# Output projections by seven block products in place of eight in a two-layer attention and expert kernel

### What is the reference?

```python
def diff_sparse_mixer(xn, w_in, w_out, ...):      # layer 0
    ...
    y = outs.transpose(1, 0, 2, 3).reshape(bsz, s_len, AB_OUT)
    return y @ w_out

def chunk_band_mixer(xn, w_in, w_out, rel_table):  # layer 1
    ...
    y = outs.transpose(1, 0, 2, 3, 4).reshape(bsz, s_len, C_HEADS * HEAD_DIM)
    return y @ w_out

def reference(x, ...):
    h = x
    for l in range(DEPTH):
        xn = rms_norm(h, ln_mix[l])
        h = h + (diff_sparse_mixer(...) if l % 2 == 0 else chunk_band_mixer(...))
        xn = rms_norm(h, ln_ffn[l])
        h = h + hier_moe(xn, ...)
    return rms_norm(h, ln_final)
```

### What does the change do?

In both layers y and w_out are cut into two by two blocks (128 tokens by 512 inputs; 512 inputs by 512 columns), and the product is formed by Strassen's scheme in seven block products of four matmuls each. VectorE makes four sums of the head outputs and one of the weight sums, GpSimd the other three weight sums; two of them stand in the two spare places, whose expert chunks are loaded after the products 7 and 6 have read them. VectorE adds the seven products into h with nine additions, the first over all of h, some over a whole token tile. The places of w_out come free after the fifth, seventh and eighth signal of the projection. In the second tile the turned copies by VectorE and ScalarE swap their halves.

```diff
-OUT_BANK = (6, 7, 4, 5)
+OUT_BANK = {1: 7, 7: 6, 4: 2, 6: 3, 5: 5, 2: 4, 3: 3}
+OUT_SUMS, OUT_ADDS = 5, 9
...
+        head_diff, head_last = (xn[:, t, 512:1024].rearrange("p (k n) -> p k n", k=4) for t in range(NT))
+        head_sum, head_sum2 = (xT[:, 4 + 2 * j:6 + 2 * j].rearrange("p a (b n) -> p (a b) n", b=2) for j in range(2))
+        out_t3, out_t2 = (spare_places[:, j].rearrange("p (k n) -> p k n", k=4) for j in range(SPARE))
+        def heads(l, i, j):
+            t, k0 = 1 - i, OUT_ORDER[l][4 * j]
+            src = qkC[:, k0:k0 + 4] if l else qB[:, 0:4] if k0 >= 4 else xT[:, 0:4]
+            return src[:, :, t * P:(t + 1) * P]
+        def out_block(l, i, j):
+            c = OUT_ORDER[l][4 * i] // KPC
+            return wo[:, c:c + 2, :, 512 * j:512 * j + 512].rearrange("p c k n -> p (c k) n")
+        def freed_by(l, c):
+            half = int(c * KPC not in OUT_ORDER[l][0:4])
+            return 7 + c % 2 if half else 5
...
-                for c in range(OUT_CHUNKS + ONCE - SPARE, OUT_CHUNKS + ONCE):
-                    chunk(l, KEPT, KEPT, c)
...
-                for m in range(OUT_CHUNKS):
-                    sp.wait_ge(s_od[l], 3 + m + 1)
+                sp.wait_ge(s_od[l], 2)
+                sp.wait_ge(s_osum, 3 * l + 2)
+                chunk(l, KEPT, KEPT, OUT_CHUNKS + ONCE - 2)
+                sp.wait_ge(s_od[l], 4)
+                chunk(l, KEPT, KEPT, OUT_CHUNKS + ONCE - 1)
+                for m in sorted(range(OUT_CHUNKS), key=lambda c: freed_by(l, c)):
+                    sp.wait_ge(s_od[l], freed_by(l, m))
                     chunk(l, 1, 1, m)
...
+            def out_weight_sums(l):
+                for c in range(OUT_CHUNKS):
+                    pool.wait_ge(s_place[l][CHUNKS + c], 16)
+                b11, b12, b22 = out_block(l, 0, 0), out_block(l, 0, 1), out_block(l, 1, 1)
+                pool.tensor_tensor(out_t3, b22, b12, ALU.subtract).then_inc(s_osum, 1)
+                pool.wait_ge(s_osum, 3 * l + 1)
+                pool.tensor_tensor(out_t2, out_t3, b11, ALU.add).then_inc(s_osum, 1)
+                pool.tensor_tensor(b12, b12, b11, ALU.subtract).then_inc(s_osum, 1)
...
-            def residual(l, q):
-                t, n = q // 2, q % 2
-                dve.wait_ge(s_od[l], q + 1 if q < 3 else 3 + OUT_CHUNKS)
-                dve.tensor_tensor(h[:, t, 512 * n:512 * n + 512], PS[:, OUT_BANK[q]], h[:, t, 512 * n:512 * n + 512], ALU.add)\
-                    .then_inc(s_h, 1)
+            def residual(l, n, product, done, dst):
+                dve.wait_ge(s_od[l], done)
+                if n > 1:
+                    dve.wait_ge(s_h, OUT_ADDS * l + n - 1)
+                dst = dst.rearrange("p (a n) -> p a n", n=512)
+                dve.tensor_tensor(dst, PS[:, OUT_BANK[product]].unsqueeze(1).broadcast_to(dst.shape), dst, ALU.add).then_inc(s_h, 1)
+            def quarter(t, b):
+                return h[:, t, 512 * b:512 * b + 512]
+            def head_sums(l):
+                n = out_sums_before(l)
+                a11, a12, a21, a22 = (heads(l, i, j) for i in range(2) for j in range(2))
+                dve.wait_ge(s_out[l], 8)
+                dve.tensor_tensor(head_diff, a11, a21, ALU.subtract).then_inc(s_xsum, 1)
+                dve.wait_ge(s_osum, 3 * l + 3)
+                dve.wait_ge(s_od[l], 1)
+                dve.tensor_tensor(out_block(l, 0, 0), out_block(l, 1, 0), out_t2, ALU.subtract).then_inc(s_xsum, 1)
+                everything = h[:, :, :].rearrange("p t n -> p (t n)")
+                if l == 0:
+                    residual(l, 1, 1, 1, everything)
+                    heads_copy(0)
+                    dve.wait_ge(s_ta, 1)
+                    dve.wait_ge(s_td, 1)
+                else:
+                    dve.wait_ge(s_out[l], UNITS - 2)
+                dve.tensor_tensor(head_sum, a21, a22, ALU.add).then_inc(s_xsum, 1)
+                dve.wait_ge(s_xsum, n + 3)
+                dve.tensor_tensor(head_sum2, head_sum, a11, ALU.subtract).then_inc(s_xsum, 1)
+                if l:
+                    residual(l, 1, 1, 1, everything)
+                residual(l, 2, 7, 2, h[:, 0])
+                if l == 0:
+                    heads_copy(1)
+                    dve.wait_ge(s_ta, 2)
+                    dve.wait_ge(s_td, 2)
+                else:
+                    dve.wait_ge(s_out[l], UNITS)
+                dve.wait_ge(s_xsum, n + 4)
+                dve.tensor_tensor(head_last, a12, head_sum2, ALU.subtract).then_inc(s_xsum, 1)
+                residual(l, 3, 4, 3, quarter(0, 0))
+                residual(l, 4, 6, 4, h[:, 0])
+                residual(l, 5, 6, 4, quarter(1, 1))
+                residual(l, 6, 5, 5, quarter(0, 1))
...
-                residual(l, 0)
-                residual(l, 1)
-                residual(l, 2)
+                head_sums(l)
                 turn_copy(l + 1, 0)
                 dve.wait_ge(s_ss, 2 * (2 * l + 1) + 1)
                 link(dve.memset(chose_before[:, :, EXPERTS:EXPERTS + 1], 0.0))
+                residual(l, 7, 5, 5, quarter(1, 1))
+                residual(l, 8, 2, 6, quarter(1, 0))
                 route(l, 0)
+                residual(l, 9, 3, 8, quarter(1, 1))
                 turn_copy(l + 1, 1)
-                residual(l, 3)
                 picks(l, 0)
...
+            def out_product(product, a, b, ks=range(4)):
+                for k in ks:
+                    last = mm(PS[:, OUT_BANK[product]], a[:, k], b[:, k], start=(k == 0), stop=(k == 3))
+                return last
 
             def early_out(l, n):
 
+                ks = range(n % 2 * EARLY // 2, (n % 2 + 1) * EARLY // 2)
                 if n == 0:
                     pe.wait_ge(s_out[l], 8)
+                    for c in range(OUT_CHUNKS):
+                        pe.wait_ge(s_place[l][CHUNKS + c], 16)
+                    copied(l, ORDER[l][-1])
+                if n < 2:
+                    last = out_product(1, heads(l, 0, 0), out_block(l, 0, 0), ks)
+                else:
+                    if n == 2:
+                        copied(l, ORDER[l][-2])
+                        pe.wait_ge(s_xsum, out_sums_before(l) + 1)
+                        pe.wait_ge(s_osum, 3 * l + 1)
+                    last = out_product(7, head_diff, out_t3, range(2, 3) if n == 3 else ks)
+                if n == 1:
+                    last.then_inc(s_od[l], 1)
+            def out_first_tile(l):
+                sums = out_sums_before(l)
+                if l == 0:
+                    pe.wait_ge(s_sub, 3)
+                    turn_heads(0)
+                out_product(7, head_diff, out_t3, [3]).then_inc(s_od[l], 1)
+                if l == 0:
+                    turned()
+                else:
+                    pe.wait_ge(s_out[l], UNITS - 2)
+                pe.wait_ge(s_xsum, sums + 2)
+                out_product(4, heads(l, 1, 1), out_block(l, 0, 0)).then_inc(s_od[l], 1)
+                if l == 0:
+                    pe.wait_ge(s_sub, 4)
+                    turn_heads(1)
+                pe.wait_ge(s_osum, 3 * l + 2)
+                pe.wait_ge(s_xsum, sums + 4)
+                out_product(6, head_sum2, out_t2).then_inc(s_od[l], 1)
+                if l == 0:
+                    turned()
+                else:
+                    pe.wait_ge(s_out[l], UNITS)
+                pe.wait_ge(s_osum, 3 * l + 3)
+                out_product(5, head_sum, out_block(l, 0, 1)).then_inc(s_od[l], 1)
+            def out_second_tile(l, ks, first_product):
+                if first_product:
+                    last = out_product(2, heads(l, 0, 1), out_block(l, 1, 0), ks)
+                    if ks[-1] == 3:
+                        last.then_inc(s_od[l], 1)
+                    return
+                if ks[0] == 0:
+                    pe.wait_ge(s_xsum, out_sums_before(l) + 5)
+                    pe.wait_ge(s_h, OUT_ADDS * l + 5)
+                out_product(3, head_last, out_block(l, 1, 1), ks).then_inc(s_od[l], 1)
...
-                if l == 0:
-                    pe.wait_ge(s_sub, 3)
-                    turn_heads(0)
-                    turned()
-                else:
-                    pe.wait_ge(s_out[l], UNITS - 2)
-                out_part(l, 0, late)
-                if l == 0:
-                    pe.wait_ge(s_sub, 4)
-                    turn_heads(1)
-                out_part(l, 1, late)
-                if l == 0:
-                    turned()
-                else:
-                    pe.wait_ge(s_out[l], UNITS)
-                out_part(l, 2, range(NK))
-                pe.wait_ge(s_h, 4 * l + 2)
-                turn(0)
-                out_part(l, 3, [0])
+                out_first_tile(l)
+                pe.wait_ge(s_h, OUT_ADDS * l + 4)
+                half_turn(0, 0)
+                out_second_tile(l, [0], True)
+                pe.wait_ge(s_h, OUT_ADDS * l + 6)
+                half_turn(0, 1)
+                turns[0] += 1
+                out_second_tile(l, [1, 2, 3], True)
                 route(l, 0)
```

(81 more changed lines are left out.)

### What did one profiled run look like?

How to read it: one execution, slowest core, us unless ns; L and a number is a source line. 1 busy time by engine, 2 the same in 40 slices (tenths; PEclk the granted TensorE clock), 3 DMA queues, 4 the chain that set the end, 5 groups by cost and what they waited for, 6 DMA issues and landing times.

```text
span 1178.1 us, 14706 instructions
## 1 busy us (share of the span) xinstructions
PE 1113.1 (94%) x5270; PEld 507.2 (43%) x5270; DVE 243.5 (21%) x643; ACT 242.0 (21%) x567; POOL 174.3 (15%) x351
## 2 busy tenths in 40 slices
PE   9999999999999988889999999999999998888897
PEld 6876533333333332323389956333333333323232
DVE  2765331000000000000156635300000000000002
ACT  2144251111211111111112233311211111111111
POOL 0003021111111111110066510211111111111100
PEclk9999999999999999999999999999999999999999
DMA  6985589999999999999998345999999999999994
GB/s 245 343 356 219 202 334 430 426 426 428 429 426 428 429 427 429 429 426 430 421 368 350 124 199 214 348 429 428 427 427 428 427 428 428 429 429 428 426 427 204
DMA packets 48590, 443.33 MB, mean 376 GB/s; under 512 B 9564, under 2 KB 14744, under 8 KB 16792
## 3 DMA queue, kind: packets, MB, share of 16 engines
q1 hardware_dynamic: 47464, 441.34, 90.3%
q10 hardware_dynamic: 1072, 1.26, 0.3%
HBM read 441.49 MB, written 1.09 MB: 376 GB/s over the span
## 4 chain that ended last, share of the span: by engine, by line
PE 64%; DMA 30%; DVE 2%; ACT 2%; issue 1%; ACTq 0%; POOL 0%; SPq 0%; DVEq 0%; POOLq 0%
PE PS L1675 22%; DMA places<-in_moe_w_up 12%; PE PS L1684 12%; DMA places<-in_moe_w_gate 11%; PE PS L1691 6%; DMA places<-in_moe_w_down 6%; PE PS L1362 5%; PE PS L1557 5%; PE PS L1425 4%; PE PS L1429 2%; PE PS L1437 1%; PE PS L1512 1%; PE PS L1541 1%; PE PS L1386 1%; PE PS L1410 1%
## 5 line engine op out<-in xcount | busy, mean ns | idle before, releaser
L1675 PE MATMUL PS<-places,mix 128*64 128x512 f32 x1984 | 442.7, 595 | 46.1 <-DMA places<-in_moe_w_up 29.7
L1675 PEld LDWEIGHTS PS<-places,mix 128*64 128x64 f32 x1984 | 141.0, 137 | 339.3 <-issue 275.7
L1684 PE MATMUL PS<-places,gain_att 128*64 128x512 f32 x960 | 213.8, 596 | 0.8 <-ACT gain_att L862 0.5
L1691 PE MATMUL PS<-mix 128*128 128x512 f32 x256 | 124.8, 608 | 0.0
L827 ACT ACTIVATE mix<-acts 128x512 f32 x120 | 76.3, 636 | 226.3 <-PE PS L1675 213.9
L1684 PEld LDWEIGHTS PS<-places,gain_att 128*64 128x64 f32 x960 | 65.8, 137 | 124.5 <-issue 122.8
L575 POOL TENSOR_TENSOR sm<-sm 128x1 f32<-128x1 f32 x32 | 6.2, 194 | 692.0 <-PE PS L1766 659.1
L1280 DVE TENSOR_TENSOR mix<-PS,mix 128x512 f32<-128x512 f32 x28 | 19.4, 691 | 418.0 <-PE PS L1675 418.0
L634 POOL TENSOR_SCALAR mix<-drop 128x64 f32<-128x64 f32 x128 | 72.6, 588 | 0.0
L1691 PEld LDWEIGHTS PS<-mix 128*128 128x128 f32 x256 | 43.2, 189 | 60.0 <-issue 60.0
L874 ACT ACTIVATE mix<-PS 128x512 f32<-128x512 f32 x32 | 19.1, 598 | 237.3 <-PE PS L1684 224.8
(11 more groups left out here) (245 smaller groups left out, 814.7 us busy)
## 6 DMA issues: line engine op xcount, KB each, us to landing
places<-in_moe_w_gate SPq DMA_DIRECT2D x56, 2048.0 KB, 24.8
places<-in_moe_w_down SPq DMA_DIRECT2D x54, 2048.0 KB, 32.3
places<-in_moe_w_up SPq DMA_DIRECT2D x52, 2048.0 KB, 30.1
places<-in_moe_w_gate SPq DMA_DIRECT2D x16, 1024.0 KB, 10.5
places<-in_moe_w_up SPq DMA_DIRECT2D x16, 1024.0 KB, 5.9
places<-in_moe_w_down SPq DMA_DIRECT2D x16, 1024.0 KB, 7.5
places<-in_c_w_in SPq DMA_DIRECT2D x12, 1024.0 KB, 20.4
places<-in_ab_w_in SPq DMA_DIRECT2D x8, 1024.0 KB, 13.9
```

The source lines that it names most:

```text
L1675: last = mm(PS[e * SLOTS:(e + 1) * SLOTS, 2 + part, :], xg[:, k, e * SLOTS:(e + 1) * SLOTS], w[e][:, kk, :], start=(k == 0), stop=(k == NK ...
L1684: last = mm(PS[e * SLOTS:(e + 1) * SLOTS, 6 + b, :], hidT[:, k, e * SLOTS:(e + 1) * SLOTS], w[e][:, 512 * b:512 * b + 512], start=(k == 0) ...
L1691: last = mm(PS[:, Y_BANK[q]], pickT[:, t], ye[:, 512 * b:512 * b + 512], start=first, stop=final)
```

### How long did it take before?

| | before |
|---|---|
| time, median of 3 runs | 1179.23 us (1179.22 to 1179.29) |
| profiled execution, its own time | 1179.88 us |
| its span in the trace | 1178.1 us |
| TensorE busy (share of the span) | 1113.1 us (94%) |
| VectorE, ScalarE, GpSimd busy | 243.5, 242.0, 174.3 us |
| bytes moved, mean rate | 443.33 MB, 376 GB/s |
| chain of waits that ended last | PE 64%, DMA 30%, DVE 2%, ACT 2% |

### Did it help?

Run time went up by 0.88%.

| | before | with the change |
|---|---|---|
| time, median of four runs | 1179.26 us (1179.22 to 1180.73) | 1189.78 us (1188.67 to 1194.13) |
| ratio, 95% interval | | 1.0088 (1.0074 to 1.0103) |
| profiled execution, its span | 1178.1 us | 1192.3 us |
| TensorE busy, granted clock | 1113.1 us, 0.998 | 1116.4 us, 0.988 |
| VectorE, GpSimd busy | 243.5, 174.3 us | 283.8, 205.4 us |

The kernel became 0.9% slower. The profiled execution of the change (1194.13 us) is the longest of its four, so the trace shows 14.2 us of loss where the medians show 10.5.

A forecast was written before the change was run, and what follows sets the result against it. TensorE was taken to set the pace in the output projection: 1179.2 us less 7.0 for fewer matmul records plus 1.7 of waiting gave 1173.9 us, between 1171.8 and 1178.0.

The forecast's parts named there:

- the term of 1.7 us for what the change adds: Output projection: TensorE waits for product 4's weight sum, 1 us in layer 1 and 0.7 in layer 0.
- 7.0 us for eight fewer matmuls in each layer: Output projection: 8 of 64 records fall away per layer at 0.435 us each, 3.5 us a layer, 7.0 in all.
- lies mostly beside TensorE: Output projection: VectorE's added work, 15.4 us against 2.8 in a stretch of some 24 us, mostly runs alongside TensorE.
- The slow way that the forecast named: Projection: in-order GpSimd and VectorE chain holds products 4, 6, 5 some 4.5 us per layer, 1181 us; slower overall: chance 0.08.
- up to 5.2: GpSimd's weight sums: up to 5.2 us for 2048 elements, 15.5 for three, from 1.29 us per sum of mostly 512.
- The expert stage moved as a whole: Expert stage, held by DMA later: its stream starts when the first pair frees chunks, so all of it moves forward.

### Why was the prediction wrong?

**The main cause.** The forecast was 1173.9 us, faster by 5.3; measured were 1189.8, slower by 10.5. The new weight sums on GpSimd, three instructions of 2048 elements in each layer, hold up VectorE in the attention: beside such an instruction (4.5 to 5.0 us) a VectorE addition with two SBUF inputs took 5.03 us in place of 0.69, the scaling of probabilities that came next took 4.08 in place of 0.69, and TensorE waited 5.78 us for that one. Two kernels were timed against the kernel before on one chip, where it took 1181.21 us. With these sums alone in the kernel before, and the projections untouched, the time rose by 1.21% (14.3 us; 11.3 to 17.4); with the change but without these sums it fell by 0.43% (5.1 us; 3.7 to 6.5). Together that is +9.2 us of the 10.5 measured; the rest is within the intervals.

**The step that failed** is the term of 1.7 us for what the change adds. The forecast took off 7.0 us for eight fewer matmuls in each layer, held that the new work of VectorE and GpSimd "lies mostly beside TensorE", and counted only that products would wait for a weight sum, 1 us in layer 1 and 0.7 in layer 0. I priced GpSimd's sums by when they end. In layer 0 they end at 79 us, 40 us before anyone needs them, so I saw no cost in them there. What they cost is what VectorE cannot do meanwhile. The trace of the change shows no product waiting for a weight sum in either layer; the wait stands in the attention, which the forecast left out. There 11.0 us are lost in layer 0 (the turn of the last attention unit's probabilities starts at 119.78 us in place of 108.77) and another 5.1 in layer 1; with what the shorter projections win back, the whole trace is 14.2 us longer. The slow way that the forecast named, the products held by the chain of sums through GpSimd and VectorE, is not what happened.

**The rule behind it.** The Trainium skill, page "SBUF — State Buffer", says in the section "Who interferes with whom" that a VectorE instruction with two SBUF inputs contends with a GpSimd instruction that reads SBUF, and in its section "Summary: rules for kernel authors" that of such two the second one to issue blocks until the first finishes. This trace agrees in both directions: VectorE's two-input instructions wait for GpSimd's sums (5.03, 4.08, 4.28 us), and GpSimd's scaling of the attention's outputs (the heads) took 2.65 us in place of 0.73 beside VectorE's weight sum of 2.71 us. VectorE instructions with one SBUF input ran beside the sums at their usual 0.69 and 0.41 us. That the hold lasts one instruction and not the whole work is shown by the sums cut into pieces of 512 elements: with as much GpSimd work at the same place no such VectorE instruction in the stretch took over 1.67 us, and the kernel became faster than before by 0.31% (0.15 to 0.46).

**The trace of the kernel before had it already.** Layer 1 runs GpSimd's 512-element sums of the input projection beside its attention. There VectorE's line 1001, the scaling of probabilities, took 1202 ns in the mean, in layer 0 the same form takes 691; one pair of lines of its timeline shows why. TensorE did not wait for it there.

```profile
L1001 DVE TENSOR_TENSOR gain_att<-gain_att,sm 128x512 f32<-128x512 f32 x8 | 9.6, 1202 | 0.3
```

```profile
652.11 1.27 POOL L591 TENSOR_TENSOR places<-places 128x512 f32<-128x512 f32 x1 [3.94 <-PE PS L1362]
652.17 1.76 DVE L1001 TENSOR_TENSOR gain_att<-gain_att,sm 128x512 f32<-128x512 f32 x1
```

I took a mean length of GpSimd's sums from this very stretch, and did not ask what stood beside them.

**The second cost** is half speed. Around TensorE's wait of 5.78 us its granted clock was 0.66 in 70 to 85 us, where it was 1.00 before the change: part of that stretch ran at 1.2 GHz, not 2.4. The eight input projection records behind the wait took 3.06 us in place of 1.89 (the two lines below, after and before). The same happens behind the wait of 2.3 us for the heads (granted clock 0.79 in 128 to 136 us). The gather of layer 1, the matmuls that collect each expert's tokens, was slow too (sixteen records in 5.41 us, 3.72 before, at a granted clock of 0.86 in 736 to 748 us), but the waits just ahead of it are at most 0.35 us, and the gather of layer 0 took 3.72 us behind the same ones. What slowed it stays open.

```profile
75.56 3.06 PE L1504 MATMUL PS<-acts,places 128*128 128x256 f32 x8
```

```profile
69.26 1.89 PE L1425 MATMUL PS<-acts,places 128*128 128x256 f32 x8
```

**What was right.** Seven products in place of eight do save what 8 of 64 records cost: in layer 1, from the attention's end to the last product, the change is 3.4 us shorter, and with all weight sums left out the kernel is 0.61% (7.2 us; 5.0 to 9.2) faster, where I had counted 7.0. VectorE's nine additions and sums of the head outputs cost TensorE next to nothing, and GpSimd's sums took 4.5 to 5.0 us each, where I had allowed up to 5.2. The expert stage moved as a whole: from the first pair of layer 1 to the end it took 433 us in both kernels.

**VectorE's own weight sum**, the one of four that GpSimd does not make, I had placed behind GpSimd in layer 1 only. It costs in layer 0, by holding GpSimd's scaling of the heads that TensorE turns soon after. The wait that the trace names is 2.3 us, 0.4 without the sum, and the ten projection records behind it took 5.8 to 6.0 us in the three kernels with that wait (the change, the change without GpSimd's sums, and the change with these sums in pieces), 4.29 without. By the medians, leaving this sum out on top of GpSimd's gained 2.5 us (1176.06 to 1173.56, with overlapping intervals). That run also drops 2.7 us of VectorE's queue, so not all of this is proven to be the hold.

**Open.** Between the runs without GpSimd's sums and without any weight sum, layer 1 also differs by 1.3 us: four projection records took 3.21 us in place of 1.88, at a granted clock of 0.66 in 690 to 695 us, with the same 1.35 us of idling ahead of them in both. Why the clock fell in one and not in the other is not known. In what way the loss varies from run to run (1188.7 to 1194.1 us) was not tried either.

### What carries over to other kernels?

An idle GpSimd is not free room: ask what VectorE runs during its instructions, and if that has two SBUF inputs and lies on a short chain to TensorE, count up to the whole length of a GpSimd instruction as a wait. If the work has to be there, cut it into short instructions; here four pieces in place of one turned +0.9% into -0.3%. And look in the profile before for the same form of instruction in two stretches: if its mean differs (691 and 1202 ns here), look for what runs beside it.

### What did the runs show of the hardware?

- A wait of TensorE can cost more than its length. 5.78 us of idling were followed by some ten microseconds at a granted clock of 0.66 to 0.71 (75 to 85 us), and the 2.3 us wait for the heads was followed by 0.79 over 8 us. It is not so each time: in the kernel before, a wait of 2.44 us for a transfer in the expert stage was followed by a granted clock of 1.00 (530 to 538 us).
- Cutting a GpSimd sum of 2048 elements into four of 512 made it longer only from between 4.5 and 5.0 us to between 5.6 and 5.7 us in layer 0, with VectorE's instructions let in between.
